# An encoder block on eight cores: the first norm by blocks of tokens, the attention mask as a multiply on VectorE

## The chip, the cores and the metric

The kernel runs on the 8 NeuronCores of one Trainium2 chip, one batch element on each core, with the same program everywhere and no traffic between cores. The metric is the time on the device in microseconds of the slowest core. Engines are named as in the profile: PE (TensorE matmul), PEld (its weight loads), DVE (VectorE), ACT (ScalarE), POOL (GpSimd), SP (SyncE, which only issues transfers here). "SPq" and "POOLq" are the queues that issue transfers.

## What is computed

One layer, for x of 2048 tokens by 1024 channels per core. The change touches the first norm, the q and k part of the input projection, the rotation tables and the attention of three groups (dilation 1, 4 and 16):

```python
h = rmsnorm(x, norm1_w)
q, k, v, conv_in, gate_logits = split(h @ w_in)
q = partial_rope(rmsnorm(q, q_norm_w), cos, sin)     # first 16 of 64 columns of a head
k = partial_rope(rmsnorm(k, k_norm_w), cos, sin)
for g, (window, dilation) in enumerate(((128, 1), (512, 4), (2048, 16))):
    # query i attends i + dilation*j for |j| <= 64, within its residue
    s = where(valid, q @ k.T / 8, -1e30)
    o_g, lse_g = softmax(s) @ v, logsumexp(s)
attn = sum over g of softmax(lse)_g * o_g
x = x + (g_a * (attn @ w_o) + g_b * conv_branch) @ w_out
x = x + (silu(gt) * up) @ w_ffn_out
```

## The kernel before

Everything is kept transposed, channels on partitions. x is 8 chunks of 128 channels by 2048 tokens, and tokens are cut into four blocks `tb` of 512. Each engine has a program of its own, a list in fixed order, and they meet at semaphores (`s_...`) only: an instruction that waits holds up all that stands behind it on its engine. Transfers are issued by SP and POOL, each of which is one queue in that order too.

**Opening.** SP loads `vecs`, x chunk by chunk (8 KB per partition, 1 MB each) and, behind the second chunk, the positions spread to 128 partitions. ACT squares each whole chunk (L608), PE sums it over channels by a matmul with ones into one bank per token block (L329), and only when all eight chunks are in can ACT form the factor (Ln at L612, Exp at L614) and DVE multiply (L807, 32 instructions) into `hT`. DVE makes the rotation angles from the positions before that, in 13 operations on 2048 columns (L775 to L800), ACT takes their sines. POOL loads two weight chunks and waits for the last chunk of x before the next six.

**Projection, per group g.** 32 units: a unit is one 128-channel chunk j of q or k for one block of 512 tokens. PE does eight matmuls (L355), and for the units before it one small sum for the head norm (L342). ACT squares (L638), takes Ln (L644) and Exp (L647), and DVE multiplies out of the PSUM bank (L838) into `qT` or `kT`. The units go chunk by chunk with tb innermost; chunks 0, 1, 4, 5 are the first half (four of the eight heads), 2, 3, 6, 7 the second.

**Rotation.** For a half `hi` (two per group) SP gathers the rows to be rotated with ten transfers (L283 to L287) into `rx` and `ry`. Four times (q = 0 to 3), DVE multiplies by cosines (L826, function `turn`), POOL multiplies by sines (L1001) and adds DVE's product (L1004). SP then scatters the rotated rows back (L289, L290). The first half's turns stand at units 18 to 21 of DVE's program, the second half's at attention steps 1 to 4 of the group. The next group's gather waits for the scatter before it.

**Attention, per group.** 16 + 16 steps in groups 0 and 1, 8 + 8 in group 2; the first of each pair is the first half. In a step n PE forms the values of 128 keys (L370), waits for the scatter if the half begins, then writes the mask (0 or -30000) into two PSUM banks with two matmuls of an identity (L385) and adds the scores (L402). ACT copies the values out (L657) and takes Exp of 1024 columns into `pT` (L662, three buffers). PE's weighted sums of step n - 1 (L420 for numerators, L426 for denominators) come behind the scores of step n, in three banks handed round; DVE copies a finished bank to the accumulator in group 0 (L852, 128x512) or adds it in groups 1 and 2 (L854). A step of group 2 finishes two banks, one of the others mostly one.

After group 2 the convolution branch, gates, output projection and the feed-forward follow.

## Time and profile before

| what | us |
|---|---|
| median of 3 runs | 1307.65 (1307.36 to 1308.79) |
| the profiled execution | 1306.71 |
| its span on the slowest core, first to last instruction | 1304.8 |
| spans of the eight cores | 1298.0 to 1304.8 |
| PE busy | 1203.6 (92%) |
| DVE busy | 519.3 (40%) |
| ACT busy | 514.2 (39%) |
| POOL busy | 220.2 (17%) |

A share of busy time is an average over stages that have different limits. The stages here are: opening to 50.7 us, projections of group 0 to 125.5, attention of group 0 to 205.7, projections of group 1 to 269.2, its attention to 353.2, projections of group 2 to 416.4, its attention to 483.9, and the rest.

### The profile page before, as it was taken

To read this page: it belongs to the slowest core of one execution; us is meant where nothing else is said; L and a number is where in the kernel's file an instruction comes from. 1 tells how busy PE (TensorE), PEld (TensorE's weight loads), DVE (VectorE), ACT (ScalarE), POOL (GpSimd) and SP (SyncE) were. 2 spreads that over 40 slices of the span, in tenths; PEclk is the share of its full clock that TensorE was granted. 3 is DMA by queue.
4 is the path that set the end of the run, shared out by engine and by line. 5 is a ranking of instruction groups with operands and counts; after the bars stand their busy time and mean duration, and the time that the engine had idled before them with its cause. 6 is when DMAs were issued, how large, how long until landed. Compare 5 with 4: busy or idle time off the path is not lost.

```text
span 1304.8 us, 20013 instructions; the slowest of 8 cores (1298.0 to 1304.8 us)
## 1 busy us (share of the span) xinstructions
PE 1203.6 (92%) x7208; PEld 584.4 (45%) x7208; DVE 519.3 (40%) x644; ACT 514.2 (39%) x756; POOL 220.2 (17%) x222
## 2 busy tenths in 40 slices
PE   2599999979999789996899999999999999999998
PEld 0144564446644564442344444444444444444443
DVE  3834333544435657427222334431134212342134
ACT  3688567955598372256223232421100111001110
POOL 0103400341004514015321313010000100001000
PEclk9999999999999989998899999999999999999999
DMA  9602502125112401365430011251210522103217
GB/s 273 133 17 52 87 11 38 28 50 82 33 24 56 75 13 33 61 107 108 146 64 1 2 64 47 52 97 33 44 22 1 87 44 33 33 1 67 47 60 199
DMA packets 37886, 79.00 MB, mean 61 GB/s; under 512 B 3744, under 2 KB 9888, under 8 KB 36256
## 3 DMA queue, kind: packets, MB, share of 16 engines
q0 software_dynamic: 19888, 37.53, 17.3%
q1 hardware_dynamic: 17904, 40.19, 11.8%
q8 instruction: 61, 1.00, 0.3%
q14 instruction: 33, 0.27, 0.1%
HBM read 93.22 MB, written 8.39 MB: 78 GB/s over the span
## 4 chain that ended last, share of the span: by engine, by line
PE 71%; ACT 7%; DMA 5%; DVE 5%; issue 5%; POOL 3%; SPq 2%; ACTq 0%; DVEq 0%; POOLq 0%
PE ps_all L596 12%; PE ps_all L578 11%; PE ps_all L581 11%; PE ps_all L370 5%; PE ps_all L493 4%; PE ps_all L544 4%; PE ps_all L485 3%; DMA arena<-arena 3%; PE ps_all L355 3%; DMA arena<-xT 2%; ACT arena L644 2%; PE ps_all L471 2%; PE ps_all L385 2%; PE ps_all L496 2%; ACT arena L647 2%
## 5 line engine op out<-in xcount | busy, mean ns | idle before, releaser
L355 PE MATMUL ps_all<-arena 128*128 128x512 bf16 x768 | 185.5, 386 | 14.0 <-DVE arena L807 13.8
L765 ACT ACTIVATE arena<-ps_all 128x512 f32<-128x512 f32 x88 | 52.6, 598 | 356.3 <-PE ps_all L578 356.3
L578 PE MATMUL ps_all<-arena 128*128 128x512 bf16 x704 | 166.3, 379 | 2.3 <-DVE arena L965 2.3
L581 PE MATMUL ps_all<-arena 128*128 128x512 bf16 x704 | 166.3, 379 | 0.0
L965 DVE TENSOR_TENSOR arena<-ps_all,arena 128x512 bf16<-128x512 f32 x88 | 60.8, 692 | 236.7 <-PE ps_all L581 235.4
L596 PE MATMUL ps_all<-arena 128*128 128x512 bf16 x704 | 152.4, 379 | 0.0
L355 PEld LDWEIGHTS ps_all<-arena 128*128 128x128 bf16 x768 | 75.4, 99 | 109.3 <-issue 22.7
L838 DVE SCALAR_TENSOR_TENSOR arena<-ps_all,vecs_sb,arena 128x512 bf16<-128x512 f32 x96 | 72.0, 750 | 103.1 <-ACT arena L647 103.0
L578 PEld LDWEIGHTS ps_all<-arena 128*128 128x128 bf16 x704 | 68.8, 98 | 85.6 <-issue 2.8
L370 PE MATMUL ps_all<-arena 128*128 128x256 bf16 (+1 forms) x848 | 102.0, 281 | 4.5 <-ACT arena L657 4.5
L581 PEld LDWEIGHTS ps_all<-arena 128*128 128x128 bf16 x704 | 68.9, 98 | 83.1
L596 PEld LDWEIGHTS ps_all<-arena 128*128 128x128 bf16 x704 | 68.9, 98 | 83.1
L977 DVE TENSOR_TENSOR arena<-ps_all,arena 128x512 f32<-128x512 f32 x96 | 66.4, 692 | 85.3 <-PE ps_all L596 85.3
L662 ACT ACTIVATE arena<-ps_all 128x1024 bf16<-128x1024 f32 x80 | 82.0, 1025 | 32.4 <-PE ps_all L402 32.2
L854 DVE TENSOR_TENSOR arena<-ps_all,arena 128x512 f32<-128x512 f32 x64 | 67.3, 1093 | 54.2 <-PE ps_all L426 54.2
L984 POOL DMA_DIRECT2D arena<-w_fi x44 | 23.4, 537 | 387.1 <-PE ps_all L581 373.4
L370 PEld LDWEIGHTS ps_all<-arena 128*128 128x128 bf16 (+1 forms) x848 | 78.3, 124 | 14.9 <-issue 5.9
L1001 POOL TENSOR_TENSOR arena<-arena 128x512 f32<-128x512 bf16 x24 | 41.4, 1726 | 201.6 <-DMA arena<-arena 199.1
L485 PE MATMUL ps_all<-arena 128*128 128x512 bf16 x256 | 63.6, 393 | 9.5 <-DVE arena L895 8.5
L1059 POOL TENSOR_TENSOR arena<-arena 128x512 bf16<-128x512 f32 x32 | 44.7, 1397 | 156.9 <-DVE arena L903 156.9
L493 PE MATMUL ps_all<-arena 128*128 128x512 bf16 x256 | 62.6, 389 | 6.2 <-DMA arena<-arena 6.2
L638 ACT ACTIVATE arena<-ps_all 128x512 bf16<-128x512 f32 x96 | 57.3, 597 | 22.3 <-PE ps_all L355 18.4
(110 smaller groups left out, 1383.0 us busy)
## 6 DMA issues: line engine op xcount, KB each, us to landing
arena<-w_fi POOLq DMA_DIRECT2D x44, 256.0 KB, 4.5
arena<-xT SPq DMA_DIRECT2D x8, 1024.0 KB, 24.7
arena<-w_in_c POOLq DMA_DIRECT2D x32, 256.0 KB, 11.5
outT<-arena SPq DMA_DIRECT2D x32, 256.0 KB, 2.9
arena<-arena SPq DMA_DIRECT2D x24, 256.0 KB, 6.9
arena<-xT SPq DMA_DIRECT2D x3, 2048.0 KB, 11.5
arena<-w_fo POOLq DMA_DIRECT2D x22, 256.0 KB, 11.0
arena<-arena SPq DMA_DIRECT2D x32, 128.0 KB, 2.8
```

The costliest lines, as they stand in the source:

```text
L355: mm = e.matmul(psb[i % 4], lhsT=wsl[:, j, kc, :], rhs=hT[:, kc, tk(tb)], start=(kc == 0), stop=(kc == 7))
L370: mm = e.matmul(psb[7][m0:m0 + nk, 256 * vi:256 * vi + 256], lhsT=keys, rhs=wv_view[:, kc, 256 * half:256 * half + 256], start=(kc == 0), ...
L485: mm = e.matmul(psb[p], lhsT=wga[:, c, kc, :], rhs=hT[:, kc, tk(tb)], start=(kc == 0), stop=(kc == 7))
L493: mm = e.matmul(psb[p], lhsT=wgb[:, c, kc, :], rhs=hT[:, kc, tk(tb)], start=(kc == 0), stop=(kc == 7))
L578: mm = e.matmul(GT, lhsT=wff[:, sg, kc, :], rhs=hT[:, kc, tk(tb)], start=(kc == 0), stop=(kc == 7))
L581: mm = e.matmul(UP, lhsT=wff[:, sg + 1, kc, :], rhs=hT[:, kc, tk(tb)], start=(kc == 0), stop=(kc == 7))
L596: mm = e.matmul(psb[4 + v % 4], lhsT=bv(A_W + fi * 512, 1024)[:, c * 128:(c + 1) * 128], rhs=aT[:, fi, tk(tb)], start=(fi == 0), stop=(fi ...
L662: e.activation(out=pT[:, n % 3, :, :, :], in_=ps_all[:, 1024 * (n % 2):1024 * (n % 2) + 1024].rearrange("p (h a t) -> p h a t", h=2, a=2), ...
L838: e.scalar_tensor_tensor(out=T.rearrange("p (r m) -> p r m", r=d)[:, :, tb * w:(tb + 1) * w], in0=residues(psb[k % 4], d), scalar=vecs[:, ...
L854: e.tensor_tensor(out=tile, in0=num, in1=tile, op=ALU.add).then_inc(s_acc, 1)
L965: e.tensor_tensor(out=aT[:, fi, tk(tb)], in0=psb[2 * (u % 2) + 1], in1=sg_t[:, u % 2, :], op=ALU.mult).then_inc(s_a, 1)
L977: e.tensor_tensor(out=x1(c, tb), in0=psb[4 + v % 4], in1=x1(c, tb), op=ALU.add).then_inc(s_res, 1)
```

## The change

It has four parts.

1. x comes by blocks of 512 tokens, three transfers a block (chunks 0 to 2, 3 and 4, 5 to 7). Their squares are taken by ACT, DVE and POOL in this order. A block is summed, its factor formed and its `hT` written before the next, and the first 16 units of group 0 go block by block (four chunks of one block, then the next block), so that the norm of the next block lies between units. The buffer of squares is one block long.
2. Angles and sines are made on 128 partitions by 256 columns. They are written to DRAM and read back spread over partitions and both orders, by eight transfers on SP behind all loads of x. The sums' ones are set by a memset; the constants come in two pieces.
3. The mask matmuls go. The masks are 1 and 0, and DVE multiplies `pT` (128x1024 bf16) by one after the Exp. The weighted sums of step n - 2 instead of n - 1 follow the scores of step n, and wait for the mask (`s_mk`).
4. The second half's turns move on DVE from steps 1 to 4 to steps 5, 7, 9, 11 in groups 0 and 1, and 3, 4, 5, 6 in group 2.

```diff
+def unit(g, k):
+    if g == 0 and k < 16:
+        return CHUNKS[0][k % 4], k // 4
+    return CHUNKS[k // 16][k // 4 % 4], k % 4
+X_PARTS = [(0, 3), (3, 5), (5, 8)]
+TURN_B = [(5, 7, 9, 11), (5, 7, 9, 11), (3, 4, 5, 6)]
...
     def sp_program(e):
-        for c in range(8):
-            e.dma_start(out=xall[c], in_=xT[c * 128:(c + 1) * 128, :]).then_inc(s_x[c], 16)
+        for tb in range(NT):
+            for i, (c0, c1) in enumerate(X_PARTS):
+                e.dma_start(out=xall[:, c0:c1, tk(tb)], in_=x4[:, c0:c1, tk(tb)]).then_inc(s_x[tb][i], 16)
+        e.wait_ge(s_tabs, 2)
+        e.dma_start(out=sines.rearrange("r (b t) -> (r b) t", b=8), in_=angk).then_inc(s_cs, 16)
...
+        e.wait_ge(s_cs, 32)
+        for tab, rows in ((stab, sines), (ctab, cosines)):
+            for o in range(4):
+                e.dma_start(out=tab[32 * o:32 * o + 32, :], in_=rows.rearrange("r (o t) -> r o t", o=1).broadcast_to([16, 2, S])).then_inc(s_tab, 16)
...
     def pe_program(e):
+        def norm_sums(tb):
+            if tb >= 2:
+                e.wait_ge(s_ln1, tb - 1)
+            for i, (c0, c1) in enumerate(X_PARTS):
+                e.wait_ge((s_sq1, s_sq1v, s_sq1p)[i], tb + 1)
+                for c in range(c0, c1):
+                    mm = e.matmul(psb[6 + tb % 2], lhsT=ones_m, rhs=sqb[:, c, :], start=(c == 0), stop=(c == 7))
+            mm.then_inc(s_ss1, 1)
...
+                    if g == 0 and i < 12 and i % 4 == 0:
+                        norm_sums(i // 4 + 1)
...
-                for hh in range(2):
...
-                    e.matmul(psb[2 * (n % 2) + hh], lhsT=cm[:, M_ID:M_ID + 128], rhs=m, start=True, stop=False)
...
-                e.wait_ge(s_p, n + 1)
+                e.wait_ge(s_mk, n + 1)
...
-                if n > STEP0[g]:
-                    weighted_sums(n - 1)
+                if n >= STEP0[g] + 2:
+                    weighted_sums(n - 2)
...
     def act_program(e):
+                if g == 0 and i < 12 and i % 4 == 0:
+                    norm_squares(i // 4 + 1)
+                if g == 0 and i < 12 and i % 4 == 2:
+                    first_norm_factor(i // 4 + 1)
...
     def dve_program(e):
+                if g == 0 and k < 12 and k % 4 < 2:
+                    first_norm(tb + 1, 4 * (k % 4), 4 * (k % 4) + 4)
+                if g == 0 and k < 8 and k % 4 == 1:
+                    norm_squares(tb + 2)
...
-            for n in range(STEP0[g], STEP0[g + 1] + 1):
-                if 1 <= n - STEP0[g] <= 4:
-                    turn(2 * g + 1, n - STEP0[g] - 1)
...
+            for n in range(STEP0[g], STEP0[g + 1] + 2):
+                if n >= STEP0[g] + 2:
+                    e.wait_ge(s_pv, n - 1)
...
+                    add_up(n - 2)
+                if n < STEP0[g + 1]:
...
+                    e.wait_ge(s_p, n + 1)
...
+                    e.tensor_tensor(out=p, in0=p, in1=m, op=ALU.mult).then_inc(s_mk, 1)
+                    if n - STEP0[g] in TURN_B[g]:
+                        turn(2 * g + 1, TURN_B[g].index(n - STEP0[g]))
...
     def pool_program(e):
+                if g == 0 and j == CHUNKS[1][0]:
+                    for tb in range(3):
+                        norm_squares(tb)
+                    e.dma_start(out=cm[:, 128:NCM], in_=cm_d[:, 128:NCM]).then_inc(s_cm, 16)
...
+                if g == 0 and j == 0:
+                    e.dma_start(out=cm[:, 0:128], in_=cm_d[:, 0:128]).then_inc(s_bd, 16)
+                    e.wait_ge(s_x[0][0], 16)
+            if g == 0:
+                norm_squares(3)
```

## Rows read from the trace of the kernel before

**Rows 1.** Busy time by stage: engine busy us (instructions), granted PE clock, DMA share, GB/s

```profile
core 3: us, PE busy (x) PEld busy (x) DVE busy (x) ACT busy (x) POOL busy (x), PEclk, DMA share, GB/s
0.00:50.70 50.70, 14.92 (x32) 3.48 (x32) 25.84 (x22) 23.21 (x19) 6.52 (x15) 1.00 0.88 233
...
69.80:125.50 55.70, 54.91 (x256) 24.66 (x254) 24.68 (x32) 51.82 (x86) 11.09 (x8) 1.00 0.18 34
125.50:205.70 80.20, 75.64 (x985) 48.38 (x984) 26.24 (x36) 46.87 (x68) 15.67 (x17) 0.98 0.26 45
...
269.20:353.20 84.00, 76.58 (x1057) 51.26 (x1056) 39.24 (x36) 46.88 (x68) 18.30 (x17) 0.98 0.27 46
...
416.40:483.90 67.50, 55.38 (x673) 43.09 (x672) 40.23 (x38) 35.76 (x45) 18.24 (x19) 0.94 0.33 56
```

**Rows 2.** Timeline of PE: steps of groups 0, 1, 2 (start, length, what)

```profile
142.00 1.05 PE L370 MATMUL ps_all<-arena 128*128 128x256 bf16 x8
142.88 0.59 PE L385 MATMUL ps_all<-cm_sb 128*128 128x512 bf16 x2
143.41 0.39 PE L402 MATMUL ps_all<-arena 64*128 64x256 bf16 x4
...
144.30 0.94 PE L370 MATMUL ps_all<-arena 128*128 128x256 bf16 x7
...
319.25 1.07 PE L370 MATMUL ps_all<-arena 128*128 128x256 bf16 x8
...
321.57 1.06 PE L370 MATMUL ps_all<-arena 128*128 128x256 bf16 x8
...
460.06 1.97 PE L370 MATMUL ps_all<-arena 128*128 128x256 bf16 x16
...
463.30 1.97 PE L370 MATMUL ps_all<-arena 128*128 128x256 bf16 x16
```

**Rows 3.** Timeline of the opening (in brackets: idle before, and what ended it)

```profile
10.57 1.28 ACT L608 ACT_TABLE_LOAD   x1 [10.57 <-DMA arena<-xT]
...
39.65 1.91 ACT L608 ACTIVATE arena<-arena 128x2048 bf16<-128x2048 f32 x1 [1.06 <-DMA arena<-xT]
...
45.20 21.29 DVE L807 SCALAR_TENSOR_TENSOR arena<-arena,vecs_sb 128x512 bf16<-128x512 f32 x32 [3.37 <-ACT arena L614]
...
50.73 3.57 PE L355 MATMUL ps_all<-arena 128*128 128x512 bf16 x8 [7.16 <-DVE arena L807]
```

**Rows 4.** Groups by line, 0 to 530 us: busy us, mean ns, idle before, releaser

```profile
L854 DVE TENSOR_TENSOR arena<-ps_all,arena 128x512 f32<-128x512 f32 x64 | 67.3, 1093 | 54.2 <-PE ps_all L426 54.2
L644 ACT ACTIVATE arena<-ps_all,cf_sb 128x512 f32<-128x512 f32 x96 | 65.6, 683 | 0.0
...
L852 DVE COPY arena<-ps_all 128x512 f32<-128x512 f32 x32 | 21.9, 691 | 46.4 <-PE ps_all L426 46.4
```

**Rows 5.** Timeline of POOL and DVE behind the attention

```profile
483.80 19.67 POOL L1038 TENSOR_TENSOR arena<-arena 128x512 bf16<-128x512 f32 x16 [37.77 <-DVE arena L854]
...
494.87 9.81 DVE L868 TENSOR_TENSOR arena<-cm_sb,vecs_sb 128x1152 bf16<-128x1152 bf16 x1
...
505.21 1.34 DVE L868 TENSOR_TENSOR arena<-cm_sb,vecs_sb 128x1152 bf16<-128x1152 bf16 x1
```

**Rows 6.** Starts of second halves on PE; landings of L290; a piece of the chain

```profile
167.24 1.04 PE L370 MATMUL ps_all<-arena 128*64 128x256 bf16 x16
...
313.97 1.04 PE L370 MATMUL ps_all<-arena 128*64 128x256 bf16 x16
...
DMA to landing us min/median/max: 5.2/7.9/10.6
...
442.27 10.46 DMA arena<-arena
...
452.98 1.01 PE L385 MATMUL ps_all<-cm_sb 128*128 128x512 bf16 x2 [4.26 <-DMA arena<-arena]
```

More of the change, by code:

```diff
@@ L137, in build_program @@
     outT = dt("outT", [D, S], F32, kind="ExternalOutput").ap()
+    sines = dt("sines", [16, S], F32, kind="Internal").ap()
+    cosines = dt("cosines", [16, S], F32, kind="Internal").ap()
     es = ExitStack()
@@ L208, in build_program @@
     sg_t = fv(8192, 1024).rearrange("p (a t) -> p a t", a=2)
-    xall = [fv(c * 2048, 2048) for c in range(8)]
-    posi = fv(A_R3 + 4096, 2048).bitcast(I32)
-    r2 = fv(A_R3 + 4096, 2048)
-    angk, ang = stab, ctab
+    xall = fv(0, 16384).rearrange("p (c t) -> p c t", c=8)
+    posi, r2, angk, ang = fv(A_WC, 256).bitcast(I32), fv(A_WC + 256, 256), fv(A_WC + 512, 256), fv(A_WC + 768, 256)
     bo32 = cm[:, M_BO:M_BO + 128]
@@ L239, in build_program @@
     s_vecs, s_cm, s_pos, s_out = sem("vecs"), sem("cm"), sem("pos"), sem("out")
-    s_x = [sem("xin%d" % c) for c in range(8)]
+    s_x = [[sem("xin%d_%d" % (tb, i)) for i in range(3)] for tb in range(4)]
+    s_bd, s_cs, s_tab, s_cw = sem("bd"), sem("cs"), sem("tab"), sem("cw")
     s_w = {k: sem("w%d" % k) for k in range(12)}
@@ L322, in loaded @@
             e.wait_ge(s_w[slot], v)
-        e.wait_ge(s_cm, 16)
-        for c in range(8):
-            e.wait_ge(s_sq1, c + 1)
-            for tb in range(NT):
-                mm = e.matmul(psb[tb], lhsT=ones_m, rhs=sqb[:, c % 2, tk(tb)], start=(c == 0), stop=(c == 7))
+        def norm_sums(tb):
[5 more added lines that the diff above has]
+                    mm = e.matmul(psb[6 + tb % 2], lhsT=ones_m, rhs=sqb[:, c, :], start=(c == 0), stop=(c == 7))
             mm.then_inc(s_ss1, 1)
+        e.wait_ge(s_eps, 1)
+        norm_sums(0)
+        e.wait_ge(s_bd, 16)
         for g in range(3):
@@ L343, in pe_program @@
                 if i < 32:
-                    j, tb, u = CHUNKS[i // 16][i // 4 % 4], i % NT, g * 32 + i
+                    (j, tb), u = unit(g, i), g * 32 + i
                     if tb == 0:
                         loaded(("qk", g, j))
-                    if g == 0 and i < 4:
-                        e.wait_ge(s_h, 8 * (tb + 1))
                     if i < 4:
@@ L800, in dve_program, with norm_squares, first_norm @@
         e.tensor_scalar(out=ang, in0=ang, scalar1=-PI, scalar2=PI, op0=ALU.max, op1=ALU.min).then_inc(s_rope, 1)
-        for c in range(8):
-            e.wait_ge(s_x[c], 16)
-        for tb in range(NT):
-            e.wait_ge(s_rstd, tb + 1)
-            for c in range(8):
-                e.scalar_tensor_tensor(out=hT[:, c, tk(tb)], in0=xall[c][:, tk(tb)], scalar=vecs[:, V_N1W + c:V_N1W + c + 1],
+        def norm_squares(tb):
+            e.wait_ge(s_x[tb][1], 16)
+            if tb >= 1:
+                e.wait_ge(s_ss1, tb)
+            e.tensor_tensor(out=sqb[:, 3:5, :], in0=xall[:, 3:5, tk(tb)], in1=xall[:, 3:5, tk(tb)], op=ALU.mult).then_inc(s_sq1v, 1)
+        def first_norm(tb, c0, c1):
+            if c0 == 0:
+                e.wait_ge(s_rstd, tb + 1)
+            for c in range(c0, c1):
+                e.scalar_tensor_tensor(out=hT[:, c, tk(tb)], in0=xall[:, c, tk(tb)], scalar=vecs[:, V_N1W + c:V_N1W + c + 1],
                                        in1=rstd1[:, tk(tb)], op0=ALU.mult, op1=ALU.mult).then_inc(s_h, 1)
-        e.wait_ge(s_tabs, 2)
+        norm_squares(0)
+        first_norm(0, 0, 8)
+        norm_squares(1)
         for g in range(3):
@@ L829, in dve_program @@
                 u = g * 32 + k
-                j, tb = CHUNKS[k // 16][k // 4 % 4], k % NT
+                j, tb = unit(g, k)
                 if g > 0 and k == 0:
@@ L1111, in _consts @@
     jq = np.arange(256)[None, :]
-    cmh[:, M_MID:M_MID + 256] = np.where((jq >= i) & (jq <= i + 128), 0.0, -30000.0)
+    cmh[:, M_MID:M_MID + 256] = np.where((jq >= i) & (jq <= i + 128), 1.0, 0.0)
     near = np.abs(np.arange(128)[None, :] - i) <= 64
-    cmh[:, M_EDGE:M_EDGE + 128] = np.where(near & (i < 64), 0.0, -30000.0)
-    cmh[:, M_EDGE + 128:M_EDGE + 256] = np.where(near & (i >= 64), 0.0, -30000.0)
-    cmh[:, M_G2:M_G2 + 128] = np.where(near, 0.0, -30000.0)
-    cmh[:, M_ID:M_ID + 128] = np.eye(128, dtype=np.float32)
+    cmh[:, M_EDGE:M_EDGE + 128] = np.where(near & (i < 64), 1.0, 0.0)
+    cmh[:, M_EDGE + 128:M_EDGE + 256] = np.where(near & (i >= 64), 1.0, 0.0)
+    cmh[:, M_G2:M_G2 + 128] = np.where(near, 1.0, 0.0)
     return cmh
```

99 lines of the change are left out of this document (56 added, 43 removed).

## Prediction, made before the changed kernel ran

> **What bounds the kernel now.** I read the table of stages first, then the order of TensorE (PE) in each stage, then who ends its waits. The first stage has PE busy 14.92 of 50.70 us [rows 1]. It is there that x arrives, is squared, summed and normalised, all before the first projection. The projection stage that follows is PE at its pace: 256 matmuls in 55.70 us, nine to a unit (eight of 128x512 and one small sum), so 1.94 to 1.96 us a unit [rows 1]. The attention stages of groups 0, 1 and 2 (80.20, 84.00, 67.50 us) are nearly full too, PE 75.64, 76.58 and 55.38 us [rows 1]. Inside a step PE runs without a gap: 2.30 us in group 0, of which the two mask matmuls hold 143.41 - 142.88 = 0.53 us before the scores can start; 2.32 us in group 1 and 3.24 in group 2 [rows 2]. The rest of the kernel is not touched and starts when the last attention sums have been added. So time is saved only by starting the projections earlier and by shorter steps, and a shorter step counts only until the next wait comes last.
>
> **The profiled run against the runs.** The sum is made against the span of 1304.8 us and the execution's 1306.71 us (1.9 us lie around the span). The median of the runs, 1307.65, is 0.9 above; I leave this difference out, and a time within 0.2% (2.6 us) counts as the same.
>
> **Part 1: first norm by blocks of tokens.** Today the first whole-row chunk of x has landed at 10.57 us and the eighth starts to be squared at 39.65 [rows 3]. That is 29.1 us for the seven other chunks of 1 MB and the 1 MB of positions: 3.6 us per MB. From the end of the last square (41.56) to the first norm multiply it takes 3.6 us (45.20), and the first unit starts at 50.73 [rows 3].
> After the change the norm of a block needs 2 MB of x. The positions shrink to an eighth and stand in front. The first chunk with all that shared the start took 10.57 us; a second MB adds 3.6, so block 0 is in at about 14 us. Blocks 1 to 3 follow every 7 to 8 us and, at 22, 30 and 38 us, are not the bound. The last three chunks are squared on GpSimd (POOL). A two-input POOL operation on 128x512 takes 19.67 / 16 = 1.23 us [rows 5], so three are 3.7 us, and the squares are done at 18. Then 3.6 us for sums, Ln and Exp as above, and eight norm multiplies at 21.29 / 32 = 0.67 us [rows 3], so unit 0, which follows them chunk by chunk, ends at about 27.5. POOL squares block 1 at the same time (from 22 us), and one of DVE and POOL can stand still for the 3.7 us (rival C): 27.5 to 31, taken as 29.5.
> Then a new loop rules three blocks. From the end of the first unit of a block: square, small sum, Ln and Exp on ScalarE (ACT), three of about 0.68 us [rows 4] and a matmul, 2.5 us; on DVE eight multiplies 5.4 us with two norm multiplies of the units between them, 0.77 us each (24.68 / 32, [rows 1]): 9.4 us. Adding PE's last matmuls gives 9.7 us, and POOL's 3.7 us of squares, if all of it locks DVE, 13.4. I take 11.5, near the middle. Unit 12 then ends at 29.5 + 34.5 = 64, 19 more units at 1.94 take 37, and 1.3 us end the stage: attention starts at 102.5 where it now starts at 125.5. **-23 us** (bounds: 93 to 110 us, so -32 to -15).
> What hides the rest: the 13 operations for the angles are on 256 columns instead of 2048 and end before block 0 is in. ACT gives its two table loads in that time. The sines and cosines leave through DRAM on the SP queue, behind all of x: written at about 40 us, then eight copies of 256 KB, 2 MB by 3.6 us, so at 50 us. They are used at unit 18, near 77 us, hence free; the cover is 25 us. The gathers of the first half start at unit 14 instead of 8, but their second set is issued at 16 as now. The weights of the second half of the units wait on POOL for three sets of squares (until about 45 us) and are needed at 72: free.
>
> **Part 2: the mask on DVE.** PE loses 160 matmuls, 0.53 us in every one of 80 steps. DVE gains a bf16 multiply of 128x1024 per step. No row shows it. Below: 0.69 us, which is what DVE takes for 512 elements of a copy [rows 4], were it to do two elements per beat. Above: 1.34 us for 1152 elements of the wide bf16 multiply [rows 5], so 1.2 us. I take 0.7, because with both inputs and the output bf16 and contiguous inside it is nearest to a packed form, and that wide multiply has a float32 factor.
> The Trainium skill ("VectorE: DVE Perf Modes", the perf-mode tier table) lets tensor_tensor of all-bf16 SBUF operands run at 2x: by it the multiply is an estimated 0.69 us; by the wide multiply alone it would be 1.2. No run here shows which.
> DVE per step, from starts (about 0.1 us less than the durations): group 0 0.6 + 0.6 = 1.2 us, under PE's new 1.77. Group 1 has on average one add of 1.09 [rows 4]: 1.0 + 0.6 to 0.7 = 1.7, just under 1.79. Group 2 has two adds: 2.0 + 0.7 = 2.7 to 2.8 against PE's 2.71: DVE is the bound at 2.80. In the sums' order a mask has a step and more of slack (sums two steps behind), so exp and mask aren't on the path, except at each group's end: there the last sums wait 0.7 us for a mask that wasn't there.
>
> **Part 3: the second half's rotation at steps 5, 7, 9, 11 (3 to 6 in group 2).** This takes away the stall of DVE at steps 1 to 4, but the second half's scores wait for the rotated rows to be scattered back. POOL's four turns each wait for DVE's product. DVE gets to step 11 about 11 x 1.8 + 5 = 25 us after the stage's start; POOL's add takes 1.3 to 1.5, SP issues for 1.2 us, and the landing takes 10.6 us at most, 5.2 at least [rows 6]. The long one is that of the second halves, where POOL sends the next weights at that moment: the chain shows 10.46 [rows 6]. So scores of step 16 start at 38.5 us at the earliest. PE would be there at 31 to 32: a new stall of 6 to 7 us in groups 0 and 1. Today step 16 starts with its values at 167.24 and 313.97 us, and its scores follow 1.4 us later (142.00 to 143.41, [rows 2]): 43.1 us into the stage of group 0, 46.2 into that of group 1 [rows 6]. In group 2 this chain already comes last: PE waits 4.26 us and starts the masks at 452.98, 36.6 us into the stage [rows 6]. There the last product moves from 20.5 us into the stage to about 25, but POOL's own pace hid most of that; I put +1.2, and the 0.9 us of slow masks before the scores go: +0.3.
>
> **Sum.** Opening -23. Group 0: 43.1 - 38.5 = -4.6 (first half), 16 x 0.53 = -8.5, +0.7 for the last mask, +0.8 for restarting after the stall: -11.6. Group 1: -7.7, -8.5, +1.0 (DVE close to its limit), +1.5: -13.7. Group 2: +0.3, 8 x 0.44 = -3.5, +0.7: -2.5. Together -50.8: 1306.7 - 50.8 = **1256 us**.
>
> **The rivals.**
> A. The scatter does not bite and the opening runs at its better end: landing 5.2 us instead of 10.5 (first halves 5 us shorter in each of two groups) and 9.7 us a block (-5): 1241. For it: the smallest landing in [rows 6]; against: POOL sends weights right behind its last turn of a second half.
> B. The mask takes 1.2 us. Step 1.9 in group 0, 2.2 to 2.3 in group 1, 3.2 in group 2: the steps after the stall then give 16 x 0.4 + 0 + 0 = 6 us instead of 19, and the first halves about 5 less: 1256 + 18 = 1274.
> C. DVE and POOL hold each other up. The trace has a DVE multiply with two SBUF inputs that lasted 9.81 us while POOL ran sixteen operations without a pause, and 1.34 us after that [rows 5]. The norm multiplies and the mask are of that kind, POOL's squares and turns are the others. With 13.4 us a block and unit 0 at 31 the opening ends at 110, and the turns of the three groups cost the steps another 5 us: 1256 + 8 + 5 = 1269. The Trainium skill ("SBUF — State Buffer", on the two sides of SBUF) has this as its rule: a DVE operation with two SBUF inputs and a GpSimd one hold a shared port exclusively for the whole instruction. By that rule the trace's 9.81 us is such a hold.
> D. Slower than before. If DVE, not PE, sets every step, the steps cost 32 x (0.6 + m) + 32 x (1.0 + m) + 16 x (2.0 + m) = 83 + 80 m, against 32 x 2.30 + 32 x 2.32 + 16 x 3.24 = 200 now. The 23 us of the opening are gone when m reaches (223 - 83) / 80 = 1.75 us. With the mask locked out so often that it averages 2.1 us, the time is 1307 + 83 + 168 - 200 - 23 = 1335. It needs POOL busy in most steps; POOL is busy for 15.67 of 80.20 us [rows 1].
>
> **How the numbers follow.** The forecast (1247 to 1264) has 0.55, A 0.16, B 0.12, C 0.13, D 0.03, and 0.01 for gains that cancel. The range from A's far end, where both better bounds meet (1238), to beyond B (1280) leaves out some 0.15. Faster 0.96, same 0.01, slower 0.03.
>
> **What would show it.** Attention of group 0 starts at 102 (93 to 110) and the first unit ends at 27 to 31 us. Steady steps: 1.78, 1.8 to 1.9 and 2.8 us. Mask rows: 0.69, or 1.2 for B. At the half of groups 0 and 1 PE has a new wait on a transfer of about 6 us, in group 2 one of about 7; none of them would make A right. Norm multiplies or masks of 2 us and more speak for C.

## The result, and the profile after

The changed kernel takes 1293.24 us (median of three runs; 1293.99 with the fourth, which took 1336.9) against 1308.22 us for the kernel before, run on the same chip: ratio 0.9886 (0.9866 to 0.9905), so 1.1% faster, which is little, but clear of the spread. The forecast was 1256, with a range down to 1238 and up to 1280. The sign was right; the size was wrong, and the time lies outside the range. The profiled execution spans 1290.7 us where the one before spans 1304.8: 14.1 us gained instead of 50.8. In some runs the cores of one die, or of both, run at a lower clock: medians and ratios here leave these runs out, and runs 5, 9 and 12 have no ratio.

First the page of the changed kernel (its head, and a line each of the parts on busy time and on costly groups):

```profile
span 1290.7 us, 19825 instructions; the slowest of 8 cores (1285.4 to 1290.7 us)
...
PE 1172.5 (91%) x6958; PEld 572.9 (44%) x7048; DVE 561.8 (44%) x728; ACT 495.1 (38%) x753; POOL 227.1 (18%) x228
...
L920 DVE TENSOR_TENSOR arena<-arena,cm_sb 128x1024 bf16<-128x1024 bf16 x80 | 63.5, 798 | 15.0 <-ACT arena L697 14.7
```

Then the busy time by stage, the stretches that answer to [rows 1]: the opening's blocks and projections up to 116.1 us, then the attention of groups 0, 1 and 2.

```profile
core 4: us, PE busy (x) PEld busy (x) DVE busy (x) ACT busy (x) POOL busy (x), PEclk, DMA share, GB/s
...
60.00:116.10 56.10, 52.11 (x217) 22.06 (x220) 28.71 (x37) 43.73 (x73) 10.47 (x8) 0.93 0.21 39
116.10:192.00 75.90, 64.91 (x922) 43.90 (x923) 47.87 (x69) 45.49 (x67) 15.70 (x17) 0.91 0.29 48
255.60:335.20 79.60, 64.73 (x993) 46.70 (x995) 60.09 (x68) 45.39 (x67) 17.06 (x17) 0.94 0.30 50
398.10:469.80 71.70, 47.81 (x642) 40.45 (x643) 50.68 (x54) 34.72 (x45) 16.04 (x19) 0.89 0.31 53
```

PE lost the work it was meant to lose (75.64 to 64.91 us busy in group 0), but only 4.3 us of the stage went with it. The stage of group 2 is 4.2 us longer than before. The granted clock is lower in all three. The waits of PE say where the rest is (in total, times, longest):

```profile
PE ps_all L427 <- DMA arena<-arena: 26.5, 3, 13.2
...
PE ps_all L444 <- DVE arena L903: 7.5, 10, 1.4
...
PE ps_all L444 <- DVE arena L920: 4.2, 4, 1.4
```

L427 are the scores, L444 the numerators of the weighted sums. Three times, once in each group, the scores wait for a transfer. Before there was one such wait, of 4.26 us [rows 6]. Cut by stage, with each attention stage cut once more at the start of its second half's scores, against the forecast:

```
                                    before   after  change  forecast
start of attention, group 0         125.5    116.1    -9.4    -23
group 0: to 2nd half's scores        43.1     41.7    -1.4     -4.6
group 0: from there                  37.1     34.2    -2.9     -7.0
group 1: to 2nd half's scores        46.2     45.1    -1.1     -7.7
group 1: from there                  37.8     34.5    -3.3     -6.0
group 2: to 2nd half's scores        36.6     42.3    +5.7     +0.3
group 2: from there                  30.9     29.4    -1.5     -2.8
```

The two projection stages between the groups last 63.6 and 62.9 us (before 63.5 and 63.2), and what follows the attention lasts 820.9 us in both kernels. Against the forecast 13.6 us are missing in the opening, 15.2 in the three first halves and 8.1 behind the stalls; the projections gave 0.2 back: 36.7 in all.

**The opening.** PE in the timeline, at the turn from block 1 to block 2 (start, length; L353 sums of the first norm, L369 small sums, L382 projection):

```profile
44.49 3.51 PE L353 MATMUL ps_all<-arena,ones_sb 128*128 128x512 bf16 x8
47.84 0.38 PE L369 MATMUL ps_all<-arena,cm_sb 128*128 128x512 bf16 x1
48.05 1.89 PE L382 MATMUL ps_all<-arena 128*128 128x512 bf16 x8
49.78 0.38 PE L369 MATMUL ps_all<-arena,cm_sb 128*128 128x512 bf16 x1
...
60.49 3.62 PE L353 MATMUL ps_all<-arena,ones_sb 128*128 128x512 bf16 x8
```

ACT (L644 is the Ln of block 2's factor, L679 the Ln of unit 4's head norm):

```profile
49.98 0.67 ACT L644 ACTIVATE arena<-ps_all,cf_sb 128x512 f32<-128x512 f32 x1
...
51.76 0.68 ACT L679 ACTIVATE arena<-ps_all,cf_sb 128x512 f32<-128x512 f32 x1
```

and DVE beside them:

```profile
53.26 0.75 DVE L883 SCALAR_TENSOR_TENSOR arena<-ps_all,vecs_sb,arena 128x512 bf16<-128x512 f32 x1 [2.33 <-ACT arena L682]
53.93 2.73 DVE L847 SCALAR_TENSOR_TENSOR arena<-arena,vecs_sb 128x512 bf16<-128x512 f32 x4
```

Unit 4, the first of block 1, is through at 44.6. Its small sum is the second L369 row (49.78; the first is that of unit 3): it stands on PE behind the eight sums of block 2 and unit 5. On ACT its Ln comes at 51.76, behind the factor of block 2 (L644 and its Exp) and the square of unit 5. Only then can DVE multiply unit 4, at 53.26, which is 8.7 us after the unit's end. The norm of block 2 (L847) stands behind that multiply; with the multiply of unit 5 in its middle it takes the other 7.3 us, until unit 8 is through at 60.6. From the first unit of one block to that of the next it is 17.5, 16.0 and 16.1 us (ends at 27.1, 44.6, 60.6, 76.7). The first is longer because x came late: the last part of block 1 had landed only at 27.4, where the forecast had 22. POOL's square then ends at 30.2, and PE waits 1.07 us for it.

And PE runs slow at the end of, and behind, the stretches in which DVE feeds it a chunk every 0.66 us: its granted clock is 0.99 from 38.9 to 44.5 us, then 0.53 to 48.0. Over three wider windows (1.00 is 2.4 GHz, 0.5 is 1.2 GHz):

```profile
core 4: us, PE busy (x), PEclk, DMA share, GB/s
...
44.50:50.00 5.50, 5.50 (x20) 0.70 1.07 207
...
60.00:65.00 5.00, 4.92 (x13) 0.52 0.28 59
...
75.00:80.00 5.00, 4.41 (x14) 0.66 0.00 0
```

The eight sums take 3.51 and 3.62 us there. By busy time and clock the three windows lose 5.50 x 0.30 + 4.92 x 0.48 + 4.41 x 0.34 = 5.5 us, the last of them mostly behind the third block (76.7).

**The half of group 0.** PE (steady steps, then the second half's first step):

```profile
124.33 1.05 PE L401 MATMUL ps_all<-arena 128*128 128x256 bf16 x8
...
126.20 1.05 PE L401 MATMUL ps_all<-arena 128*128 128x256 bf16 x8
...
149.37 1.04 PE L401 MATMUL ps_all<-arena 128*64 128x256 bf16 x16
157.75 0.64 PE L427 MATMUL ps_all<-arena 64*64 64x256 bf16 x8 [7.34 <-DMA arena<-arena]
```

The step is 1.87 us, not 1.77. PE is at the half at 149.37 and stands for 7.34 us. The chain of work says for what (start, length):

```profile
142.85 0.73 DVE arena L920
...
143.75 0.69 DVE arena L871
...
144.58 1.28 POOL arena L1064
145.92 0.62 SPq L312
146.58 10.92 DMA arena<-arena
```

DVE between two turns in group 0, a mask behind all turns (178.97), and (last two rows) in group 2 (L920 mask, L871 turn, L901 copy):

```profile
140.81 1.44 DVE L920 TENSOR_TENSOR arena<-arena,cm_sb 128x1024 bf16<-128x1024 bf16 x1
142.18 0.68 DVE L901 COPY arena<-ps_all 128x512 f32<-128x512 f32 x1
142.78 1.05 DVE L920 TENSOR_TENSOR arena<-arena,cm_sb 128x1024 bf16<-128x1024 bf16 x1
143.75 0.68 DVE L871 TENSOR_TENSOR arena<-arena 128x512 f32<-128x512 bf16 x1
...
178.97 0.69 DVE L920 TENSOR_TENSOR arena<-arena,cm_sb 128x1024 bf16<-128x1024 bf16 x1
...
420.95 1.71 DVE L920 TENSOR_TENSOR arena<-arena,cm_sb 128x1024 bf16<-128x1024 bf16 x1
422.58 1.01 DVE L871 TENSOR_TENSOR arena<-arena 128x512 f32<-128x512 bf16 x1
```

and POOL, whose weight transfers follow its last turn:

```profile
144.57 1.27 POOL L1064 TENSOR_TENSOR arena<-arena 128x512 bf16<-128x512 f32 x1 [1.29 <-DVE arena L871]
145.79 4.31 POOL L1044 DMA_DIRECT2D arena<-w_in_c  x8
```

A mask is 0.69 us alone, but 1.05 to 1.75 us beside POOL's turns. In these steps DVE, not PE, sets the pace: a turn every 4.14 us in group 0 (two steps of 1.87 would be 3.74), one every 4.5 us in group 2 (the step is 2.83).

Behind each stall PE comes back slow:

```profile
149.40:157.70 8.30, 1.01 (x22) 0.74 (x16) 1.30 (x2) 1.14 (x2) 0.69 (x2) 0.75 1.27 188
157.70:164.20 6.50, 6.45 (x62) 4.03 (x63) 2.64 (x5) 2.43 (x3) 0.00 (x0) 0.53 0.86 161
164.20:187.50 23.30, 23.30 (x357) 16.05 (x356) 15.60 (x24) 16.94 (x26) 0.00 (x0) 1.00 0.01 2
```

For 6.5 us the clock is 0.53. The two steps done in that time are 3.7 us of work by the lengths of the same matmuls at 1.00, so the restart costs 2.8 us. In groups 1 and 2 the clock is 0.64 for 4.5 and 4.7 us, and the same working gives 1.4 us each.

### The profile page after: what moved, and what is told of

It is laid out like the page before. It is cut to its first block, busy times and chain, and to the rows that moved or that the text cites. A ratio compares the mean times of both kernels' runs of the same rounds, so it can differ in the third digit from the quotient of the medians.

```text
span 1290.7 us, 19825 instructions; the slowest of 8 cores (1285.4 to 1290.7 us)
## 1 busy us (share of the span) xinstructions
PE 1172.5 (91%) x6958; PEld 572.9 (44%) x7048; DVE 561.8 (44%) x728; ACT 495.1 (38%) x753; POOL 227.1 (18%) x228
## 4 chain that ended last, share of the span: by engine, by line
PE 74%; DVE 8%; issue 6%; ACT 5%; DMA 4%; SPq 1%; POOL 1%; DVEq 0%; ACTq 0%; POOLq 0%
PE ps_all L620 12%; PE ps_all L605 11%; PE ps_all L602 11%; PE ps_all L382 8%; PE ps_all L401 5%; PE ps_all L517 4%; PE ps_all L568 4%; PE ps_all L509 3%; DMA arena<-arena 3%; PE ps_all L495 2%; PE ps_all L520 2%; PE ps_all L444 2%; ACT arena L679 2%; DMA arena<-xT 2%; DVE arena L903 2%
## 5 line engine op out<-in xcount | busy, mean ns | idle before, releaser
L382 PE MATMUL ps_all<-arena 128*128 128x512 bf16 x752 | 188.3, 386 | 12.8 <-DVE arena L847 10.7
L602 PE MATMUL ps_all<-arena 128*128 128x512 bf16 x687 | 164.8, 379 | 3.2 <-DVE arena L1025 2.3
L605 PE MATMUL ps_all<-arena 128*128 128x512 bf16 x692 | 165.2, 379 | 0.6
L620 PE MATMUL ps_all<-arena 128*128 128x512 bf16 x691 | 151.8, 379 | 0.7
L382 PEld LDWEIGHTS ps_all<-arena 128*128 128x128 bf16 x768 | 75.4, 99 | 113.2 <-issue 30.4
L697 ACT ACTIVATE arena<-ps_all 128x1024 bf16<-128x1024 f32 x80 | 81.8, 1023 | 27.9 <-PE ps_all L427 27.8
L903 DVE TENSOR_TENSOR arena<-ps_all,arena 128x512 f32<-128x512 f32 x64 | 67.0, 1091 | 27.9 <-PE ps_all L450 27.7
L509 PE MATMUL ps_all<-arena 128*128 128x512 bf16 x250 | 63.3, 394 | 10.2 <-DVE arena L955 8.9
L1061 POOL TENSOR_TENSOR arena<-arena 128x512 f32<-128x512 bf16 x24 | 37.9, 1579 | 187.3 <-DMA arena<-arena 184.8
L920 DVE TENSOR_TENSOR arena<-arena,cm_sb 128x1024 bf16<-128x1024 bf16 x80 | 63.5, 798 | 15.0 <-ACT arena L697 14.7
## 6 DMA issues: line engine op xcount, KB each, us to landing
arena<-xT SPq DMA_DIRECT2D x3, 2048.0 KB, 13.3
```

The costliest lines, as they stand in the source:

```text
L382: mm = e.matmul(psb[i % 4], lhsT=wsl[:, j, kc, :], rhs=hT[:, kc, tk(tb)], start=(kc == 0), stop=(kc == 7))
L509: mm = e.matmul(psb[p], lhsT=wga[:, c, kc, :], rhs=hT[:, kc, tk(tb)], start=(kc == 0), stop=(kc == 7))
L602: mm = e.matmul(GT, lhsT=wff[:, sg, kc, :], rhs=hT[:, kc, tk(tb)], start=(kc == 0), stop=(kc == 7))
L605: mm = e.matmul(UP, lhsT=wff[:, sg + 1, kc, :], rhs=hT[:, kc, tk(tb)], start=(kc == 0), stop=(kc == 7))
L620: mm = e.matmul(psb[4 + v % 4], lhsT=bv(A_W + fi * 512, 1024)[:, c * 128:(c + 1) * 128], rhs=aT[:, fi, tk(tb)], start=(fi == 0), stop=(fi ...
L697: e.activation(out=pT[:, n % 3, :, :, :], in_=ps_all[:, 1024 * (n % 2):1024 * (n % 2) + 1024].rearrange("p (h a t) -> p h a t", h=2, a=2), ...
```

## The experiments

Two theories stood at the start. One: the missing time is where the stage table puts it, in three separate mechanisms (the ring of the opening, the late second-half scatter, DVE stretched by POOL). The other: DVE's mask itself sets the steps and all that follows from them. The edits are against the changed kernel, except in run 11; where a run builds on another, the diff shows what it adds. The start of the attention differs between kernels with the same opening (114.2 to 117.8), by up to 2 us from the changed kernel's 116.1, and differences of that size are not read.

**1. The opening alone.** Mask again by PE and sums one step behind, turns at steps 1 to 4, as before.

```diff
+                    e.matmul(psb[2 * (n % 2) + hh], lhsT=cm[:, M_ID:M_ID + 128], rhs=m, start=True, stop=False)
...
-                    e.tensor_tensor(out=p, in0=p, in1=m, op=ALU.mult).then_inc(s_mk, 1)
```

> The change's opening and table path alone, with the mask matmuls, the sums one step behind and the turns at steps 1 to 4 as before. If the parts add up, only the start of attention moves: from 125.5 to about 116 us as in the changed kernel, stages of attention stay at 80.2, 84.0 and 67.5 us, and the time is about 1298 us (-9 to -10). Rival: the parts hinder each other (tables or weights come late in the changed kernel only because attention is shorter), then the start or a stage differs from these by over 2 us.

1297.7 us, ratio 0.9920 (0.9903 to 0.9937). Attention starts at 115.6, and the attention stages last 80.2, 84.2 and 65.6 us (before 80.2, 84.0, 67.5). The opening is worth its 10 us by itself. What is left for the mask and the turns together is 1297.7 - 1293.2 = 4.5 us of a forecast of 27.8.

**2. Turns at steps 1 to 4.**

```diff
-TURN_B = [(5, 7, 9, 11), (5, 7, 9, 11), (3, 4, 5, 6)]
+TURN_B = [(1, 2, 3, 4)] * 3
```

> The changed kernel with DVE's turns of the second half back at steps 1 to 4. Theory (the moved turns hold POOL back, and so the scatter that the second half waits for): POOL ends its four turns some 6 to 8 us earlier (at about 139 instead of 146 us in group 0), PE's waits for that transfer (26.5 us in the three groups) fall to under 12 us; the gather now stalls DVE at step 1 and PE loses some 3 to 4 us of it per group again. Sum: 1289 us, 5 less than the changed kernel. Rival (that stall costs as much as the late scatter): 1294 us, waits only change their name.

1287.8 us, ratio 0.9840 (0.9821 to 0.9859): 5.4 us faster than with the turns spread out. Stages 75.0, 77.9, 69.8. The wait on the transfer is gone in groups 0 and 1 and is 6.48 us in group 2. But L444 now waits 13.3 us for the adds L903 (7.5 before the edit): DVE's steps 1 to 4 are too full. So moving the turns late was a loss in this kernel; both places cost.

**3. DVE's order in the opening.** The whole norm of block b + 1 stands ahead of the multiply of unit 4b, its squares behind.

```diff
+                if g == 0 and k < 12 and k % 4 == 0:
+                    first_norm(tb + 1, 0, 8)
+                    if k < 8:
+                        norm_squares(tb + 2)
...
-                if g == 0 and k < 12 and k % 4 < 2:
-                    first_norm(tb + 1, 4 * (k % 4), 4 * (k % 4) + 4)
```

> The changed kernel with all eight norm multiplies and the squares of DVE for the next block put ahead of DVE's multiply for the first unit of a block, instead of behind those of its first two units. Theory (a block takes 16 us because the norm of the next one stands behind a unit's multiply, which stands behind eight sums and another unit on PE): a block takes 10.5 to 12 us, attention starts at about 102 to 105 instead of 116 us, 1281 us. Rival (x's landing or the port that DVE and POOL share sets the 16 us): start of attention stays within 2 us of 116 and the time at 1294.

1295.9 and 1298.3 us, ratio 0.9915 (0.9891 to 0.9939), attention at 117.8: no gain, as the rival said. A block still takes 16 us; PE waits in front of the first unit of each (4.87, 4.49 and 3.35 us; the first in its timeline)

```profile
44.23 3.33 PE L382 MATMUL ps_all<-arena 128*128 128x512 bf16 x8 [4.87 <-DVE arena L887]
```

for L887, the multiply of the unit whose PSUM bank it needs. DVE's order alone only moves the wait. The run shows something else. This is DVE, norm of block 1 (eight multiplies), while POOL did one 2.75 us square (from 36.23):

```profile
34.30 7.88 DVE L847 SCALAR_TENSOR_TENSOR arena<-arena,vecs_sb 128x512 bf16<-128x512 f32 x8 [5.96 <-ACT arena L646]
```

Eight such multiplies alone take 5.39 us (run 12 has them).

**4. The next weights behind the scatter.** POOL waits for the second half's scatter before it issues the weights of the next group.

```diff
                     e.wait_ge(s_proj, 32 * g)
+                    e.wait_ge(s_scat, 64 * g)
...
+        e.wait_ge(s_scat, 192)
```

> The changed kernel with POOL waiting for the second half's scatter before it sends the next weights. Theory (the scatter takes 10 us because eight weight transfers of POOL are sent right behind it): the longest landing of the scatter falls from 10.9 to 5.5 us, PE's waits for it fall by 5 us in each group, 1279 us. Rival (the scatter of the second half is slow by itself, or the weights then come late): landings stay near 10 us, or projections wait for weights, 1294 us or more.

1277.3 us, ratio 0.9756 (0.9733 to 0.9780): 16.0 us faster by one wait a group. The three attention stages give 13.7 us of it; the attention also starts 1.9 us earlier, which is within what is not read. Landing times of the scatter L313, first the changed kernel

```profile
DMA to landing us min/median/max: 5.2/7.8/10.9
```

then this one

```profile
DMA to landing us min/median/max: 5.2/5.2/5.3
```

PE's three waits fall to 1.67, 1.30 and 8.55 us (from 7.34, 5.95, 13.19), stages 72.8, 73.4 and 67.3. The wait in group 0:

```profile
150.19 0.41 PE L427 MATMUL ps_all<-arena 64*64 64x256 bf16 x8 [1.67 <-DMA arena<-arena]
```

Behind the short waits PE works on at a clock of 1.00 (150.2 to 156 us, and 291 to 296), behind that of 8.55 us at 0.59. So a stall costs its length and, where it was long here, its restart.

**5. Most of the mask left out.** The multiply takes only the first 8 of each 256 (or 128) columns, so this kernel leaves out most of the mask.

```diff
-                    e.tensor_tensor(out=p, in0=p, in1=m, op=ALU.mult).then_inc(s_mk, 1)
+                    e.tensor_tensor(out=p[:, :, 0:8], in0=p[:, :, 0:8], in1=m[:, :, 0:8], op=ALU.mult).then_inc(s_mk, 1)
```

> The changed kernel, its mask multiply cut to 8 of each 256 (or 128) columns, so most of the mask is left out; every wait and every other instruction stays. If DVE's time for the mask sets steps (rival), 0.5 to 0.6 us less per step shows in all of them: 10 to 30 us less, 1265 to 1284. Theory (PE sets the steps, the mask is beside it except at the groups' ends, where it meets POOL's turns, and in POOL's chain to the scatter): steady steps of group 0 stay 1.87 us, and 3 to 6 us go at the ends and in the turns: 1289 us.

1285.4 and 1286.0 us, some 7.5 us faster: more than the 3 to 6 us expected, and just short of the rival's 10 to 30. Stages 73.2, 77.3, 69.1: 2.3 to 2.7 us less each, with the waits on the transfer nearly as long (6.38, 6.59, 12.89) and the steady step of group 0 still 1.87 us (128.13, 130.00, 131.87). The mask's own time doesn't set the steady step. What it costs lies in the stretched turn steps (group 0 has none left: every step from the third to the half is 1.88 us or less) and at the ends of the groups. This is against the second theory. The cut mask is 0.17 us in the median of its 80 instructions, and the longest is 1.43: next to POOL its length isn't that of its own work.

**6. Weights behind the scatter, and turns close together.** As 4, and

```diff
+TURN_B = [(4, 5, 6, 7), (4, 5, 6, 7), (2, 3, 4, 5)]
```

> The changed kernel with POOL's next weights behind the scatter and DVE's turns at steps 4 to 7 (2 to 5 in group 2). Theory (the scatter of the second half comes last, so both its start and its length count, until PE arrives first): PE's waits for it go from 26.5 us to under 5 in all, 1270 us. Rival (the two gains are the same gain): 1277, as with the weights alone.

1274.7 us, ratio 0.9743 (0.9723 to 0.9763). Stages 69.6, 73.1, 64.0 against 80.2, 84.0, 67.5 before: -10.6, -10.9, -3.5. The forecast had -11.6, -13.7, -2.5 for the three, 27.8 in all; here it is 25.0. That the two sums lie so near is partly luck: the forecast had 6 to 7 us of waiting for the scatter in each of groups 0 and 1, and here there is none (in group 2 it is 4.17 us), so other costs have taken its place, among them 10.4 us that L444 waits for the adds L903. Against 4 the three stages are 6.8 us shorter, but the attention starts 3.7 us later, and the medians differ by 2.6 us only, which hardly stands clear of the spread.

**7. The first norm's sums ahead.** As 3, and on PE the sums of block b + 1 stand ahead of the first unit of block b; ACT takes the factor one or two units later.

```diff
+                    if g == 0 and i in (4, 8):
+                        norm_sums(i // 4 + 1)
...
-                if g == 0 and i < 12 and i % 4 == 2:
+                if g == 0 and i in (2, 5, 9):
                     first_norm_factor(i // 4 + 1)
```

> The changed kernel with the norm multiplies ahead of the units' as before, and in addition the eight sums of the next block on PE ahead of a block's first unit instead of behind it, its factor on ACT one step earlier. Theory (a block's 16 us are a ring: norm of a block, its first unit on PE, sums of the next, factor, norm; no order on DVE alone can shorten it): the ring loses the unit (5 us with its wait), a block takes about 11 us, attention starts at 101 to 105 instead of 116 us, 1282 us. Rival (landing of x or DVE's own work sets a block): a block stays at 15 to 16 us, 1294 us.

Ratio 0.9878 (0.9845 to 0.9911), 1290.7 us: as a time this isn't clear of the changed kernel. The first units of blocks 1 to 3 start at 45.0, 57.9 and 70.2: 12 to 13 us a block instead of 16. Attention at 112.4, which is 3.7 us earlier than in the changed kernel and 5.4 earlier than in run 3. The ring of PE's order was real, but a block was expected at 11 us and the attention at 101 to 105: the 23 us are not there yet. PE's order alone, with DVE's as in the changed kernel, was not run.

**8. Both together** (6 and 7, no other edit).

> All of it together: sums and norm ahead, weights behind the scatter, turns at steps 4 to 7 (2 to 5 in group 2). If the opening and the second halves are separate places, the gains add: 1294 - 12 - 24 = 1258 us. If an earlier start of attention meets tables or weights that are not there, 1265 or more.

Ratio 0.9708 (0.9682 to 0.9733); 1269.6 and 1269.9 us. Attention at 113.0, stages 70.7, 73.1, 64.5. The parts add up: 2.6 us from 7 and 18.6 from 6 would make 1272.1. The 1258 us expected were missed because 12 and 24 us had been counted for them.

**9. Squares ahead of the norm.** As 7, with DVE's squares of block b + 2 ahead of the norm of b + 1, and ACT's right behind its factor.

```diff
                 if g == 0 and k < 12 and k % 4 == 0:
-                    first_norm(tb + 1, 0, 8)
                     if k < 8:
                         norm_squares(tb + 2)
+                    first_norm(tb + 1, 0, 8)
```

> As the run with sums and norm ahead, and in addition DVE's and ACT's squares of the block after next taken before DVE's norm multiplies of the next block. There a block took 12.5 us, since the sums waited for squares that stood behind the norm: sums 2, factor with ACT's queue 3, norm 5.4, squares 1.2. Theory (what stands between one norm and the next sets a block): one square of 1.2 us and the waits in front of the sums leave the ring, a block takes about 10.5 us, attention starts at 106 to 109 us instead of 112.4, 1286 us. Rival (DVE and ACT are full, or x lands too late): attention starts within 1.5 us of 112.4, 1290 us.

1287.9 and 1292.0 us, attention at 112.8: no gain over 7, as the rival said. First units at 45.7, 59.5 and 70.5. The norm of block 1 on DVE

```profile
34.39 10.39 DVE L851 SCALAR_TENSOR_TENSOR arena<-arena,vecs_sb 128x512 bf16<-128x512 f32 x8
```

now overlaps two squares of POOL:

```profile
35.24 3.15 POOL L1074 TENSOR_TENSOR arena<-arena 128x1536 bf16<-128x1536 f32 x1 [4.82 <-DMA arena<-xT]
...
41.49 2.74 POOL L1074 TENSOR_TENSOR arena<-arena 128x1536 bf16<-128x1536 f32 x1 [0.42 <-DMA arena<-xT]
```

and takes 10.39 us: 5.39 alone, 7.88 beside one square, 10.39 beside two. Each square holds DVE for 2.5 us. That this ate the gain of the earlier squares is likely (in run 7 the norm of block 1 ran beside one square and took 7.88 us), but no run shows it apart.

**10. The best so far.** 9 with the weights behind the scatter, and

```diff
+TURN_B = [(4, 5, 6, 7), (4, 5, 6, 7), (1, 2, 3, 4)]
```

> That opening with the weights behind the scatter and the turns at steps 4 to 7, in group 2 at 1 to 4. If places add: 1270 (all of it together before) less 4 to 6 for the opening and 2 to 3 for group 2, whose scatter still came 4.1 us late: 1262 us. If turns at step 1 of group 2 stall on the gather: 1266.

1267.9 us, ratio 0.9693 (0.9677 to 0.9709), where 1262 was expected: the opening gained nothing over 8, group 2 some 2 us. Stages 68.7, 73.1, 62.3, the one wait on the transfer left is 1.35 us (group 2). Attention at 113.3.

**11. The one wait in the kernel before.** The edit of 4 in the unchanged kernel.

> The kernel before, with POOL's next weights behind the second half's scatter. Theory (before the change PE came to the second half of groups 0 and 1 after the scatter had landed, so its length cost nothing there; only group 2's 4.3 us wait can go): the scatter lands in 5.2 us instead of 10.5, but only 4 to 6 us are gained, 1303 us. Rival (late weights in the way of the scatter cost as much before the change as after it, 17 us): 1291 us.

1300.9 us, ratio 0.9949 (0.9932 to 0.9965): 6.8 us. Stages 80.3, 85.5 and 61.1 (before 80.2, 84.0, 67.5; why group 1 got longer is open). In groups 0 and 1 the long scatter was hidden and its shortening is worth nothing; in group 2 the wait of 4.26 us [rows 6] and what came with it is gone. The same edit is worth 16.0 us in the changed kernel: there all three scatters come last.

**12. The norm one unit further forward.** As 10, with the norms of blocks 2 and 3 ahead of the multiplies of units 3 and 7.

```diff
-                if g == 0 and k < 12 and k % 4 == 0:
-                    if k < 8:
-                        norm_squares(tb + 2)
-                    first_norm(tb + 1, 0, 8)
+                if g == 0 and k in (0, 3, 7):
+                    if k < 7:
+                        norm_squares(2 + k // 3)
+                    first_norm(1 + (k + 1) // 4, 0, 8)
```

> The version of the run before last (1267.9 us), with one edit in the opening: the norm of blocks 2 and 3 stands on DVE ahead of the multiply of unit 3 and of unit 7, no longer of unit 4 and 8. Theory: what is left of the ring is DVE's queue. The multiply of unit 3 waits for its small sum, which PE does behind unit 5, that is behind a unit of the next block, and only when that multiply is through does the norm of block 2 start; with the norm one unit further forward, blocks 2 and 3 come 2 to 3 us earlier each, the attention of group 0 starts at 107 to 109 us (now 113.3), and the time is 1262 to 1264. Rival: the ring is bound by squares, sums and factor (DVE waits for the factor in front of the norm, wherever the norm stands, and now unit 3's multiply stands behind that wait too): the attention starts at 112 to 115 us and the time is 1267 to 1270.

1263.3 us, on one run only, so without an interval. The execution that was profiled took 1280.9 us: cores 0, 1, 4 and 5 span 1259.6 to 1263.9 us, the others 1277.9 to 1279.4. The start of the attention is on firmer ground: 106.8 us on core 4 and 107.4 on core 3, 6 us earlier than in 10. PE in the timeline of core 4 (L353 sums, L384 projection):

```profile
39.11 1.89 PE L353 MATMUL ps_all<-arena,ones_sb 128*128 128x512 bf16 x8
42.16 1.89 PE L384 MATMUL ps_all<-arena 128*128 128x512 bf16 x8 [1.16 <-DVE arena L891]
...
53.91 2.80 PE L353 MATMUL ps_all<-arena,ones_sb 128*128 128x512 bf16 x8
```

and DVE, the norms of blocks 2 and 3:

```profile
45.01 5.38 DVE L851 SCALAR_TENSOR_TENSOR arena<-arena,vecs_sb 128x512 bf16<-128x512 f32 x8
...
58.32 5.39 DVE L851 SCALAR_TENSOR_TENSOR arena<-arena,vecs_sb 128x512 bf16<-128x512 f32 x8 [1.73 <-ACT arena L648]
```

The eight sums of block 2 take 1.89 us where the clock is full (in the changed kernel 3.51), those of block 3 still 2.80. PE's waits inside the ring are 3.04 us at most, and from 65 us on the clock is 1.00 throughout. From block 1 to 2 and from 2 to 3 the 16 us fell to 14.4 and 9.9. DVE's queue and PE's queue both closed a loop through the same small sum: changing DVE's alone gave nothing (run 3), changing both gave 3.7 us (run 7) and then 9.3.

## Why the prediction was wrong

**The opening: the loop "from the end of the first unit of a block", 9.7 to 13.4 us and taken as 11.5, failed; a block took 16.0 to 17.5 us.** The path up to unit 0 was right: unit 0 ends at 27.1 (forecast 27 to 31), POOL's square is 2.75 us (bounded by 3.7). Block 1 landed 5.4 us later than forecast, which cost the first loop 1 to 1.5 us and the others nothing. The loop was put together from the lengths of ACT, DVE and one matmul, as if PE took each small sum at once. From the end of unit 4 to its multiply on DVE I counted 2.5 us, and it took 8.7: these 6.2 us on top of the 9.7 are the 16. I left out what stands ahead in each queue: on PE the sums of the next block (3.5 us) and unit 5 (1.9 us) between unit 4 and its small sum, on ACT the factor of the next block and the square of unit 5 (1.8 us) ahead of its Ln. Three blocks took 76.7 - 27.1 = 49.6 us instead of 34.5; unit 0 was 2.4 us ahead of the forecast and the rest of the stage 1 us behind it, which makes the 13.6 us that are missing. Runs 7 and 12 show it by taking it apart. Run 3, which changed only DVE's order, gained nothing. I also took PE at full clock; behind the stretches in which it was fed one chunk every 0.66 us it ran at 1.2 GHz, and the eight sums took 3.5 us instead of 1.9, part of the same 16 us. How much each of the two would be alone isn't settled, since run 12 improves both. POOL's lock, for which the sum had up to 3.7 us a block, cost 0.6 us in block 1 (four multiplies in 3.29 us instead of 2.73) and nothing in block 2. The lower bound of 93 us was not even what its own terms give (27.5 + 3 x 9.7 + 37 + 1.3 = 95).

**The mask: price right, place nearly right.** "I take 0.7": a mask is 0.69 us. Rival B (1.2) is false, D too. By the Trainium skill ("VectorE: DVE Perf Modes", the perf-mode tier table), all-bf16 SBUF operands let tensor_tensor run at 2x; the row agrees at 0.69, though the mask is read again and again over an outer dimension. The step of group 0 fell by 0.43 us instead of 0.53: from the start of the values to the next matmul it was 0.88 us with the mask matmuls (142.00 to 142.88, [rows 2]) and is 0.98 without them (124.33 to 125.31). Over 32 steps in groups 0 and 1 (16 in each second half) that is 3.2 us. The steady steps are otherwise as forecast: 1.87 (1.77), 1.89 (1.79 to 1.9), 2.83 (2.80).

**The scatter: the mechanism was right, and when the last turn is done was 3 to 7 us off.** The forecast said 6 to 7 us of new wait in groups 0 and 1, landing 10.5, second-half scores at 38.5 us into the stage. Measured: waits 7.34 and 5.95, landing 10.92, scores at 41.7 and 45.1. The failed step is "DVE gets to step 11 about 11 x 1.8 + 5 = 25 us after the stage's start": POOL's last add ends 29.8, 34.1 and 31.5 us into the three stages, where the sum had about 27. It priced every step at the steady 1.8 and 2.8 us. In groups 0 and 1 this failed in two places. The first product of the half comes at 15.3 and 17.0 us into the stage, where 5 x 1.8 + 5 gives 14: the first steps of a stage are slow and, in group 1, so are steps with two adds. Then the three intervals between turns last 12.4 and 13.4 us instead of 10.8. For these intervals I had the cause as rival C, with 5 us over three groups; turns in group 2 come every 4.5 us (adds 2.0, mask 1.7, turn 1.0, less overlaps) and those three intervals alone cost 5. "There the last product moves ... to about 25 ... I put +1.2" was the worst of the sum: +5.7 for group 2's first half, not +0.3. With the scatter long and all steps before it shortened, nothing gained ahead of it counted: hence -1.4 and -1.1 for -4.6 and -7.7. Run 4 shows it: with the same late turns but a landing of 5.2 us the stages give 13.7 us more.

**The restart: "+0.8 for restarting after the stall" failed.** It cost 2.8 us in group 0, where the clock was 0.53 for 6.5 us, and 1.4 us in group 1. It was a number without a row. PE had waited 4.26 us in group 2 [rows 6], and the trace of before has a granted clock of 0.50 behind that wait (core 3: us, PE busy (x), PEclk, DMA share, GB/s):

```profile
452.90:458.00 5.10, 5.02 (x38) 0.50 1.12 209
```

Of what is left behind the stalls, the tail is small: L444 waits 0.84 us for a copy and 0.19 for a mask at the end of group 0, 1 us for the 0.7 forecast. So group 0 behind the stall: 16 x 0.43 = 6.9, less 2.8, less 1.0, gives 3.1 (measured 2.9).

**The rivals.** A's landing of 5.2 did not occur at the second halves of the changed kernel but is exactly what run 4 makes. C was true as a mechanism; in the changed kernel it stretched the turn steps and, by 0.6 us, the norm of block 1, and in runs 3 and 9 that norm by much more. The Trainium skill ("SBUF — State Buffer", on the two sides of SBUF) has a DVE operation with two SBUF inputs and a GpSimd one that reads SBUF hold a shared pair of ports exclusively, the first of them for its whole instruction. The rows of runs 3 and 9 agree, 2.5 us of standstill for each square of 2.75 us or more. The chances were wrong too: forecast and rivals differed in sizes of known terms, and the range had no case in which the opening's loop itself was incomplete. That alone, 13.6 us, puts 1256 at 1270, still inside the range. The attention stages take the other 23.3 us, 15.2 ahead of the second halves' scores (where the late scatter is) and 8.1 behind them (steps 3.2, restarts 2.6, the rest not worked out).

## What to carry to other kernels

When a stage is cut into blocks and a loop closes through several engines, write the loop down with each engine's queue in program order; what counts is what stands ahead of the loop's instruction in each queue, not its own length. A step moved later shifts all that depends on it: price the steps up to it with the contention they will have, and ask what else is issued at the moment its transfer starts. Where a transfer comes last, put bulk loads that aren't urgent behind it; here one wait a group gave 16.0 us, more than the whole change (15.0).
